# Order of scaling, squaring and the first index products at the start of a decoder step

**Profiler page.** One profiled execution on the slowest core, in us unless ns is written; L12 is line 12 of the kernel. 1 busy time (PEld: TensorE's weight loads), 2 busy tenths in 40 slices (PEclk: granted clock), 3 DMA queues, 4 the chain that ended last, 5 costly groups with the idle time before them and its releaser, 6 DMA issues.

```text
span 814.0 us, 17256 instructions
## 1 busy us (share of the span) xinstructions
PE 772.5 (95%) x6315; PEld 654.1 (80%) x6315; DVE 513.2 (63%) x984; ACT 450.3 (55%) x902; POOL 100.9 (12%) x113
## 2 busy tenths in 40 slices
PE   5997999999999998999999999999999999999994
PEld 4862577745776653469999999999999999999993
DVE  4638999999574436864878785444447755544444
ACT  4546555511386565766568787443347777633440
POOL 0797353300000001000000000000000100000000
PEclk9998999999999999999999999999999999999997
DMA  8454429999829999643135555555555655555451
GB/s 314 153 167 151 145 105 336 390 394 382 289 65 360 308 339 387 226 163 133 46 115 178 170 170 176 182 169 171 177 173 185 213 180 170 172 176 181 162 174 55
DMA packets 69792, 166.90 MB, mean 205 GB/s; under 512 B 8995, under 2 KB 14628, under 8 KB 69348
## 3 DMA queue, kind: packets, MB, share of 16 engines
q1 hardware_dynamic: 64484, 145.54, 52.6%
q10 hardware_dynamic: 2592, 10.59, 3.7%
q0 software_dynamic: 2656, 9.98, 3.3%
HBM read 161.40 MB, written 4.67 MB: 204 GB/s over the span
## 4 chain that ended last, share of the span: by engine, by line
PE 84%; DVE 5%; ACT 4%; DMA 3%; issue 3%; SPq 1%; DVEq 0%; ACTq 0%
PE bank L1950 48%; PE bank L1517 9%; PE bank L1757 5%; PE bank L1931 5%; PE bank L1627 3%; PE bank L1733 3%; PE bank L1662 3%; DMA regX<-in_cv 1%; DMA regQ<-in_ck 1%; PE bank L1855 1%; PE bank L1867 1%; DVE scp L1100 1%; PE bank L1600 1%; PE bank L1641 1%; PE bank L1880 1%
## 5 line engine op out<-in xcount | busy, mean ns | idle before, releaser
L1367 DVE TENSOR_TENSOR w_lo<-w_raw,w_hi 128x1024 fp32r<-128x1024 f32 x128 | 156.8, 1225 | 120.4 <-ACT w_hi L927 119.8
L927 ACT CAST w_hi<-w_raw 128x1024 fp32r<-128x1024 f32 x128 | 134.1, 1048 | 88.6 <-DMA w_raw<-in_w_mlp 88.6
L1950 PE MATMUL bank<-hn_hi,w_hi 128*128 128x272 f32 x512 | 148.0, 289 | 0.9 <-ACT regQ L909 0.9
L1950 PE MATMUL bank<-h_lo,w_hi 128*128 128x272 f32 x512 | 148.5, 290 | 0.0
L1950 PE MATMUL bank<-hn_hi,w_lo 128*128 128x272 f32 x512 | 148.1, 289 | 0.0
L1950 PE MATMUL bank<-h_hi,w_hi 128*128 128x272 f32 x512 | 147.7, 289 | 0.0
L1950 PE MATMUL bank<-h_hi,w_lo 128*128 128x272 f32 x512 | 147.6, 288 | 0.0
L1950 PE MATMUL bank<-hn_lo,w_hi 128*128 128x272 f32 x512 | 147.1, 287 | 0.0
L1950 PEld LDWEIGHTS bank<-hn_hi,w_hi 128*128 128x128 f32 x512 | 96.3, 188 | 1.2 <-ACT regQ L909 1.1
L1950 PEld LDWEIGHTS bank<-hn_lo,w_hi 128*128 128x128 f32 x512 | 96.4, 188 | 0.1
L1950 PEld LDWEIGHTS bank<-h_hi,w_hi 128*128 128x128 f32 x512 | 96.5, 188 | 0.0
(11 more groups left out here) (288 smaller groups left out, 1386.3 us busy)
## 6 DMA issues: line engine op xcount, KB each, us to landing
w_raw<-in_w_mlp SPq DMA_DIRECT2D x128, 512.0 KB, 3.4
arena<-in_ck SPq DMA_DIRECT2D x96, 256.0 KB, 5.3
arena<-in_cv SPq DMA_DIRECT2D x96, 256.0 KB, 4.4
regQ<-in_ck SPq DMA_DIRECT2D x32, 256.0 KB
regX<-in_cv SPq DMA_DIRECT2D x32, 256.0 KB, 4.1
wring<-in_w_in ACTq DMA_DIRECT2D x12, 512.0 KB, 5.9
wring<-in_w_in SPq DMA_DIRECT2D x8, 512.0 KB, 8.4
regX<-in_xT SPq DMA_DIRECT2D x4, 544.0 KB, 5.7
```

The source lines that it names most:

```text
L927: nc.scalar.copy(w_hi[n % 4][:, :], w_raw[n % 4][:, :]).then_inc(w_hi_rd, 1)
L1367: vec.tensor_tensor(w_lo[n % 4][:, :], w_raw[n % 4][:, :], w_hi[n % 4][:, :].bitcast(F32), ALU.subtract).then_inc(w_lo_rd, 1)
L1950: ins = pe.matmul(out, lhs[s][:, k * P:(k + 1) * P], rhs(k), start=(first and k == 0 and i == 0), stop=(last and k == KT - 1 and i == 2))
```

**Old kernel.**

| what | before |
|---|---|
| time, median of 3 runs | 816.04 us (815.47 to 817.55) |
| span of the profiled execution | 814.0 us |
| TensorE busy | 772.5 us (95%) |
| VectorE busy | 513.2 us (63%) |
| ScalarE busy | 450.3 us (55%) |
| GpSimd busy | 100.9 us (12%) |
| transfers | 166.90 MB, mean 205 GB/s |

**Task.**

```python
def _rmsnorm(x, g):
    y = xf * lax.rsqrt(jnp.mean(xf * xf, axis=-1, keepdims=True) + EPS)
    return (y * g).astype(x.dtype)

hn = _rmsnorm(x, g_pre_mix)
xl, gate, q, k, v, qi, ki, wi = _split_proj(hn @ w_in)
...
qi = _rope(qi.reshape(B, T, IDX_HEADS, IDX_DIM), pos)
ki = _rope(ki[:, :, None, :], pos)[:, :, 0, :]
...
x = x + _rmsnorm(mix, g_post_mix)
f = jnp.square(jax.nn.relu(_rmsnorm(x, g_pre_ffn) @ w_ff1)) @ w_ff2
x = x + _rmsnorm(f, g_post_ffn)
```

**Modification.** ScalarE issues the first index weight tile right behind the parameters; the sync queue issues the other three. ScalarE runs a small activation that depends on the parameters alone. Both engines scale all of their blocks first and square them in a second loop. On TensorE both halves of the first index tile come ahead of all sums of squares, which stood half before and half between them.

```diff
@@ sync
-            load_tiles(eng, QI, range(CT))
+            load_tiles(eng, QI, range(1, CT))
@@ scalar
             eng.dma_start(par[:, :], par_d).then_inc(par_in, 16)
+            load_tiles(eng, QI, range(1))
 
             eng.wait_ge(par_in, 16)
+            nc.scalar.activation(root_eps[:, :], par[:, 0:1], ACT.Identity)
             for k in range(0, KT, 2):
                 eng.wait_ge(x_in[k // 2], 16)
                 nc.scalar.activation(xgT[:, k, :], xT[:, k, :], ACT.Identity, scale=par[:, G_PRE_MIX + k:G_PRE_MIX + k + 1]).then_inc(xg_even, 1)
+            for k in range(0, KT, 2):
                 nc.scalar.activation(hnT[:, k, :], xT[:, k, :], ACT.Square).then_inc(sq_even, 1)
@@ vector
                 vec.tensor_scalar(xgT[:, k, :], xT[:, k, :], par[:, G_PRE_MIX + k:G_PRE_MIX + k + 1], None, ALU.mult).then_inc(xg_odd, 1)
+            for k in range(1, KT, 2):
                 link(vec.tensor_tensor(hnT[:, k, :], xT[:, k, :], xT[:, k, :], ALU.mult))
@@ tensor
-            squares_in(0, 2)
             for m in range(CT):
                 w = weights(QI, m)
                 if m == 0:
                     product(E_QI, 0, lambda k: w[:, k, :], xgT, ready=input_ready)
-                    squares_in(2, 4)
                     product(E_QI + 1, 1, lambda k: w[:, k, :], xgT)
+                    squares_in(0, KT // 2)
                 else:
                     tile_product(E_QI + 2 * m, w, xgT)
```

**After the run.** The edit hardly moved the run time (+0.42%).

The change makes the kernel slower: 818.92 us median of 20 runs against 815.37 us of before on the same chip, ratio 1.0042 (95% interval 1.0028 to 1.0056), which is about 3.4 us. The forecast was 816.4 us, 814.6 to 818.2 us, so a rise of 0.4 us on the 816.04 us measured by then; the case "slower by over 0.3%" had been given 0.09.

What follows compares the result with a forecast made beforehand. The prediction took the chain from last sum of squares through GpSimd to the index key as the bound; sums 0.5 us later added some 0.4 us to 816.04 us, giving 816.4 us, range 814.6 to 818.2 us.

Steps and rivals of the forecast that it cites:

- slower by over 0.3%: Whole kernel: the time rises by more than 0.3%; chance 0.09.
- The chain: Index stage: last sum of squares, reciprocals, row numbers, 36 us of GpSimd, then index key set the end.
- the wait: TensorE idle ahead of the rotated index key: predicted to grow to about 5 us from 1.59 us.
- a lead of 3 us: TensorE's index products: the third product was to start some 3 us sooner than before.
- a lateness of 0.4 us: End of the kernel: sums ending 0.5 us later move the index key, raising the time by some 0.4 us.
- the end of the first product: TensorE, first index tile: the first product was to end near 11.5 us.
- the second product: TensorE, first index tile: about 3.7 us long, ending near 15.2 us.
- four sums of 0.92 us: TensorE, behind both products: sums of squares ending near 19.2 us, 0.5 us later than before.
- The slower case that the prediction named: Kernel start: tile takes input rows' bandwidth, sums end near 20.7 us, idle TensorE restarts at lower clock; 819 us.

**Why the prediction was wrong.**

**Main cause.** The change puts both halves of the first index tile ahead of the sums of squares, and everything that GpSimd does in this stage hangs on the last of these sums. It ends at 21.76 us instead of 18.71 us, the row numbers for GpSimd's gathers come at 25.80 us instead of 22.75 us, and the rotated index key, for which TensorE waits, reaches it at 63.71 us instead of 60.63 us. With the sums put between the two halves and all else of the change kept, the kernel took 1.0001 (0.9985 to 1.0017) of the time before; with the order changed alone it took 1.0073 (1.0048 to 1.0098). With the row numbers computed ahead of the norm, the sums still late, it took 0.9995 (0.9979 to 1.0011), so the lateness reaches the end through GpSimd's chain.

**The chain was read rightly.** The prediction said that the end is set by last sum, reciprocals, row numbers, 36 us of GpSimd and index key, and that what TensorE gains ahead of the key only lengthens its wait. From the sum to the row numbers pass 4.04 us in both kernels (18.71 to 22.75, 21.76 to 25.80), and the 3.05 us by which the sums are late stand as 3.08 us at the index key. That the wait came near the forecast (about 5 us; 5.29 us measured, 1.59 us before) is luck: the forecast made it of a lead of 3 us and a lateness of 0.4 us, and measured are a lead of 0.6 us and a lateness of 3.1 us.

**The step that failed is the end of the first product** (the first index weight tile with the first half of the tokens, 16 matmul records). The prediction had it near 11.5 us, the second product 3.7 us later, and four sums of 0.92 us behind that near 19.2 us, 0.5 us later than before, which made 0.4 us in the end. The second product took 3.7 us and the sums 3.83 us, as forecast. The weight tile, too, released TensorE early enough, at 7.50 us: at 0.23 us a record (22.16 us for 96) the 16 records of the first product would have ended at 11.2 us. But the first product ended near 14.3 us, because TensorE's records came at about half of that rate until some 13.5 us. This 2.8 us is the miss: the sums ended at 21.76 us instead of 19.2 us.

That rate could be read in the profile of before, where the first eight records of sums took 3.97 us and the next eight, the same work, 2.00 us:

```profile
8.78 3.97 PE L1503 MATMUL bank<-regR,averager 128*128 128x272 f32 x8 [8.78 <-DVE regR L1028]
```

Against the kernel before, the 3.05 us add up so: 32 records stood between TensorE's start and the end of the last sum, 48 stand there now, which adds 16 x 0.23 = 3.7 us. The earlier start gives back 8.78 - 7.50 = 1.28 us, but at half rate this is worth only half. TensorE needed 18.71 - 8.78 = 9.93 us for 32 records (7.4 us at 0.23 us each), then 14.26 us for 48 (11.0 us), a loss of 2.5 us before and of 3.2 us after, so 0.6 us of the 1.28 us went again.

**What it overlooked in the old order.** The first half of the sums used to run while TensorE waited for the weight tile, which came last: with the order alone changed, TensorE stood still until 10.85 us for the tile, where before it had begun sums at 8.78 us. So, if the tile landed as late in the kernel before, some 2 of their 3.76 us (8.78 to 12.54 us) filled a wait, and all of them ran in the slow part of the start. The new order moved these sums, and 3.7 us of product that nobody waits for, onto the one path that sets the index key.

**The slower case that the prediction named** came near the time (819 us), but not by its way, in which the weight tile takes bandwidth from the input rows, the sums end near 20.7 us, and TensorE restarts at a lower clock after the longer wait. The tile does not hold up the input rows enough to matter: the last block is scaled by 10.92 us, before TensorE needs it, and with tile and loops as in the change and the sums between the halves the loss is gone. Nor does the longer wait cost much. The granted clock (TensorE's share of 2.4 GHz) is 0.50 behind it in both kernels, here before and then after (us from to, length, then busy time of TensorE, its weight loads, VectorE, ScalarE and GpSimd with their counts, granted clock, DMA share, GB/s):

```profile
62.00:68.00 6.00, 5.64 (x22) 3.03 (x24) 3.78 (x10) 3.88 (x15) 4.78 (x5) 0.50 0.35 96
64.00:70.00 6.00, 4.81 (x23) 2.75 (x21) 3.28 (x10) 3.95 (x21) 4.49 (x5) 0.50 0.66 196
```

From the first transpose of the index key to the matmuls on cached index keys pass 19.21 us before (60.63 to 79.84) and 19.29 us after (63.71 to 83.00).

**What to carry to other kernels.**

When two pieces of work share an engine, ask which one another engine is waiting for: here 3.7 us of sums fed a 36 us chain on GpSimd, and 3.7 us of product fed a wait that was already there. Work that fills the wait for a transfer is free as far as that wait goes, so before it is moved behind the transfer, its whole length has to be put on the path. And an estimate for the start of a kernel should be made from the spacing of records at the start: here 0.45 us a record, against 0.23 us later. A small step that needs none of the late data (the row numbers) should not stand behind it in an engine's program order: moved up, it took back all that the order had cost.

**What the runs showed of the hardware that was not expected.**

**Half rate that the granted clock does not show.** In the changed kernel TensorE's records come at about half the later rate until some 13.5 us, while the granted clock reads 1.00 all along. The busy times by stretch of the changed kernel (columns as above, TensorE's count first):

```profile
8.00:13.00 5.00, 5.00 (x12) 3.71 (x11) 3.16 (x7) 3.94 (x7) 0.00 (x0) 1.00 1.02 415
14.00:18.00 4.00, 4.00 (x19) 3.30 (x18) 2.41 (x4) 0.40 (x1) 0.00 (x0) 1.00 0.90 322
```

12 records lie in the first 5 us and 19 in the later 4 us, and TensorE is busy throughout both, so it is the record itself that takes longer. The Trainium skill, page "TensorE: Matmul & The Clock Gate", section "Part 1: The HAM clock gate (the "warmup" mystery)", says that the engine's default is the half clock and that activity releases it. The record rate agrees. The 1.00 is not a reading: the trace's first record on the clock stands at 13.61 us, where the rate rises, and ahead of it, without a record, the column stays at 1.00. A start of TensorE is better read from the spacing of its records than from that column. When the rate rises differs from execution to execution: near 13.0 us with the row numbers ahead of the norm, whose TensorE starts as in the changed kernel (7.59 us), and near 11.5 us with the sums between the halves.

**VectorE's products and GpSimd's rotation take turns.** With the row numbers early, GpSimd's first rotation falls together with VectorE's eight products that norm the rows. Those take 11.43 us there, 8.05 us in the changed kernel, whose GpSimd was issuing gathers during the first seven. The row of the timeline of VectorE with the row numbers early, and that line's products (ns min/median/max of one):

```profile
27.00 11.43 DVE L1057 TENSOR_TENSOR regR<-regM,regQ 128x544 f32<-128x544 f32 x8
...
L1057 DVE TENSOR_TENSOR regR<-regM,regQ x8: 710/1292/3507, 27.0 to 34.9; 128x544 f32<-128x544 f32 x8
```

and in the changed kernel, with GpSimd's steps beside the last of them:

```profile
27.19 8.05 DVE L1055 TENSOR_TENSOR regR<-regM,regQ 128x544 f32<-128x544 f32 x8
...
L1055 DVE TENSOR_TENSOR regR<-regM,regQ x8: 712/720/3598, 27.2 to 31.6; 128x544 f32<-128x544 f32 x8
...
32.02 1.35 POOL L515 TENSOR_TENSOR lx<-lx,regQ 128x544 f32<-128x544 f32 x1
33.31 1.34 POOL L516 TENSOR_TENSOR lx<-lx,regQ 128x544 f32<-128x544 f32 x1
```

A product takes 0.72 us beside gathers. The last one of the changed kernel starts at 31.65 us and takes 3.60 us, while two steps of GpSimd's rotation run through at 1.35 and 1.34 us. With the row numbers early three products take 1.85 to 1.88 us each beside the first rotation, whose three steps take 1.69, 1.81 and 1.72 us, and the last one 3.51 us beside two steps of the second, of 1.34 us. So it is now one engine and now the other that waits. The Trainium skill, page "SBUF — State Buffer", section "Who interferes with whom", says that a VectorE instruction with two inputs in SBUF contends with a GpSimd instruction that reads SBUF. These rows agree. They fit two engines that exclude each other for whole instructions; no run was made to test that by itself.
